# Side jobs of the MLP moved to earlier units of the weight pipeline

**Trace summary.** How to read it: one execution, slowest core, us unless ns; L and a number is a source line. 1 busy time by engine, 2 the same in 40 slices (tenths; PEclk the granted TensorE clock), 3 DMA queues, 4 the chain that set the end, 5 groups by cost and what they waited for, 6 DMA issues and landing times.

```text
span 2440.1 us, 31272 instructions
## 1 busy us (share of the span) xinstructions
PE 2410.9 (99%) x11503; PEld 2005.7 (82%) x11503; DVE 1903.4 (78%) x2079; ACT 1337.6 (55%) x1600; POOL 259.4 (11%) x394
## 2 busy tenths in 40 slices
PE   8999999999999999999999899999999999999999
PEld 7888888888888888878878788888888878878877
DVE  5788888875579888888888666666688888888797
ACT  5556665554456455455556555555555555564563
POOL 1011111111011000000011111101200010010010
PEclk9999999999999999999999999999999999999999
DMA  7777777767778668577677665555886677677684
GB/s 207 225 223 228 229 225 228 226 216 238 219 240 254 205 217 257 181 234 223 214 234 231 194 215 188 181 179 180 258 258 219 217 231 216 224 229 223 195 254 160
DMA packets 288112, 535.36 MB, mean 219 GB/s; under 512 B 22319, under 2 KB 55441, under 8 KB 286977
## 3 DMA queue, kind: packets, MB, share of 16 engines
q1 hardware_dynamic: 264736, 457.87, 59.4%
q0 software_dynamic: 22976, 75.91, 11.1%
q10 hardware_dynamic: 288, 0.11, 0.0%
HBM read 498.09 MB, written 35.72 MB: 219 GB/s over the span
## 4 chain that ended last, share of the span: by engine, by line
PE 63%; issue 26%; DMA 5%; DVE 3%; POOL 2%; ACT 1%; SPq 0%; POOLq 0%; ACTq 0%
PE acc L514 9%; PE acc L516 9%; PE acc L515 9%; PE acc L689 7%; PE acc L690 7%; PE acc L691 7%; DMA spread<-work 4%; POOL work L2036 2%; PE aux L514 2%; PE aux L515 2%; PE aux L516 2%; PE aux L530 1%; PE aux L531 1%; PE aux L529 1%; PE aux L715 1%
## 5 line engine op out<-in xcount | busy, mean ns | idle before, releaser
L1081 ACT ACTIVATE w_hi<-w_raw 128x1024 fp32r<-128x1024 f32 x392 | 413.2, 1058 | 404.5 <-PE acc L691 326.9
L689 PE MATMUL acc<-w_hi,stationary 128*128 128x512 f32 x1564 | 610.1, 390 | 10.6 <-DVE w_lo L1616 10.6
L1310 DVE TENSOR_TENSOR w_lo<-w_raw,w_hi 128x1024 fp32r<-128x1024 f32 x353 | 427.8, 1220 | 241.9 <-ACT w_hi L890 241.3
L690 PE MATMUL acc<-w_lo,stationary 128*128 128x512 f32 x1564 | 608.7, 389 | 0.0
L691 PE MATMUL acc<-w_hi,stationary 128*128 128x512 f32 x1564 | 608.5, 389 | 0.0
L1616 DVE TENSOR_TENSOR w_lo<-w_raw,w_hi 128x1024 fp32r<-128x1024 f32 x392 | 476.2, 1219 | 162.1 <-ACT w_hi L1081 156.9
L890 ACT ACTIVATE w_hi<-w_raw 128x1024 fp32r<-128x1024 f32 x353 | 370.2, 1058 | 310.7 <-PE acc L516 156.7
L514 PE MATMUL acc<-w_hi,stationary 128*128 128x512 f32 x960 | 379.4, 395 | 0.0
L516 PE MATMUL acc<-w_hi,stationary 128*128 128x512 f32 x960 | 374.0, 390 | 0.0
L515 PE MATMUL acc<-w_lo,stationary 128*128 128x512 f32 x960 | 373.8, 389 | 0.0
L689 PEld LDWEIGHTS acc<-w_hi,stationary 128*128 128x128 f32 x1564 | 293.5, 188 | 77.1 <-DVE w_lo L1616 16.6
(11 more groups left out here) (245 smaller groups left out, 2901.0 us busy)
## 6 DMA issues: line engine op xcount, KB each, us to landing
w_raw<-in_w_up SPq DMA_DIRECT2D x200, 512.0 KB
w_raw<-in_w_down SPq DMA_DIRECT2D x192, 512.0 KB
w_raw<-in_ssm_w_in SPq DMA_DIRECT2D x129, 512.0 KB
w_raw<-in_ssm_w_out SPq DMA_DIRECT2D x64, 512.0 KB
work<-in_w_down SPq DMA_DIRECT2D x64, 512.0 KB
w_raw<-in_w_kv SPq DMA_DIRECT2D x64, 512.0 KB
work<-in_w_up SPq DMA_DIRECT2D x56, 512.0 KB
spread<-work POOLq DMA_DIRECT2D x44, 512.0 KB, 5.1
```

The source lines that it names most:

```text
L689: pe.matmul(o, xh, hi[:, k], start=starts[t] and k == 0, stop=False)
L690: pe.matmul(o, xh, lo[:, k], start=False, stop=False)
L1081: a.activation(whi[:, unit % RING, :], raw[:, slot, :], ACT.Copy).then_inc(sem("hi_made"), 1)
L1310: v.tensor_tensor(wlo[:, s, :], raw[:, pos.raw_slot(off), :], whi[:, s, :].bitcast(F32), ALU.subtract).then_inc(sem("lo_made"), 1)
```

**Timings so far.**

- time, median of 3: 2440.69 us (2439.33 to 2441.86)
- profiled execution: 2441.86 us, its span 2440.1 us
- TensorE busy: 2410.9 us (99%)
- VectorE busy: 1903.4 us (78%)
- ScalarE busy: 1337.6 us (55%)
- DMA: mean 219 GB/s
- granted TensorE clock: 0.999

**Task.**

```python
def sq_relu_mlp(h, w_up, w_down):
    return jnp.square(jax.nn.relu(h @ w_up)) @ w_down

def reference(...):
    h = x
    for l in range(DEPTH):
        ...                                   # mixer or attention, with its residual
        h = h + sq_relu_mlp(rms_norm(h, mlp_norm_w[l]), w_up[l], w_down[l])
    return h
```

**Patch.** It moves side jobs to other unit indices, on ScalarE (first hunk) and on VectorE, in both MLPs. `late` is pair 1 of chunk 0. No operation is added or left out.

```diff
@@ ScalarE, mlp
-                                if j == (8 if late else 7):
+                                if j == (8 if late else 5):
                                     up_hi(c, 0)
-                                if j == (10 if late else 9):
+                                if j == (10 if late else 7):
                                     sums_hi(4, 2 + c, sums[0])
-                                if j == 14:
+                                if j == 11:
                                     up_hi(c, 1)
                             if p == 2:
-                                if j == 3:
+                                if j == 4:
                                     relu(c, 3)
-                                if j == 6:
+                                if j == 5:
                                     up_hi(c, 2)
-                                if j == 14:
+                                if j == 12:
                                     up_hi(c, 3)
                             if p == 3 and c == 3 and after is not None:
-                                if j in (3, 6, 16):
-                                    resid_squares({3: 0, 6: 1, 16: 2}[j], R + 12 + {3: 1, 6: 2, 16: 3}[j])
-                                if j in (12, 15):
-                                    resid_hi(j // 15, T_carry + j // 15 + 1, after)
-                            if j == (12 if late else 11 if p == 1 else 9):
+                                if j in (2, 4, 16):
+                                    resid_squares({2: 0, 4: 1, 16: 2}[j], R + 12 + {2: 1, 4: 2, 16: 3}[j])
+                                if j in (8, 11):
+                                    resid_hi(j // 10, T_carry + j // 10 + 1, after)
+                            if j == (12 if late else 9):
                                 ...
                                 first_form(start, made, free, n)
@@ VectorE, mlp
-                            if j == 3:
+                            if j == 2:
                                 t2(made)
@@ VectorE, mlp, p == 1
-                                if j == (8 if late else 7):
+                                if j == (8 if late else 5):
                                     up_sums(c)
                                     up_lo(c, 0)
-                                if j == (11 if late else 10):
+                                if j == (11 if late else 8):
                                     sums_lo(4, 2 + c, sums[0])
-                                if j == 14:
+                                if j == 11:
                                     up_lo(c, 1)
                             if p == 2:
-                                if j == 2:
+                                if j == 3:
                                     add_half(layer, 1, start - 1)
-                                if j == 4:
+                                if j == 5:
                                     turn_up(c, 3)
-                                if j == 6:
                                     up_lo(c, 2)
-                                if j == 14:
+                                if j == 12:
                                     up_lo(c, 3)
                             if p == 3:
                                 if j in (1, 3):
                                     add_down(layer, c, j // 2, R, start - 3 + j)
-                                if carry and j in (2, 5):
-                                    turn_resid(j // 3, R + 13 + j // 3, T_carry + j // 3 + 1)
-                                if carry and j in (12, 15):
-                                    resid_lo(j // 15, T_carry + j // 15 + 1, after)
-                            if j == (13 if late else 12 if p == 1 else 10):
+                                    if carry:
+                                        turn_resid(j // 2, R + 13 + j // 2, T_carry + j // 2 + 1)
+                                if carry and j in (8, 11):
+                                    resid_lo(j // 10, T_carry + j // 10 + 1, after)
+                            if j == (13 if late else 10):
                                 add_forms(start, made)
```

**Estimate beforehand.** TensorE was taken as the bound in the two MLPs, with VectorE late at its waits. Plus 0.7 us a pair six times made 4 us, for 2444.5 us, between 2437 and 2450.

**After the run.** Run time went up by 2.3%.

The changed kernel took 2496.22 us (median of 4, 2494.32 to 2500.48) against 2440.68 us; the ratio is 1.023, 95% interval 1.0212 to 1.0248. It is slower by 55.5 us. The profiled execution took 2500.51 us, its span is 2498.8 us, the mean granted TensorE clock 0.991.

What follows compares the result with a forecast made beforehand.

Steps and rivals of the forecast that it cites:

- the sum: Pair 1, chunks 1 to 3 of each layer: waits with restarts 2.5 us for 1.8, plus 0.7 six times, 4 us.
- the token sums and `up_lo` delay unit 6: Pair 1, chunks 1 to 3: four token sums and the 1.22 us `up_lo` now precede unit 6, a wait of 0.7 us.
- the sums of the forms delay unit 11: Pair 1, chunks 1 to 3: four sums of 0.69 us now precede unit 11, which waits some 1.4 us.
- the waits that go: Pair 1, chunks 1 to 3: old TensorE waits of 0.61 and 0.71 us, about 1.8 us a pair with restarts.
- the moved t2: Pair 1: t2 goes up from j=3 into idle time, taking 1.13 us off 2.04 us idle before the sixth unit.
- The extra 0.2 us that was foreseen for unit 9: Pair 1, chunks 1 to 3: unit 9 waits some 0.2 us where it waited 0.61.
- The end of layer 0: VectorE, busy without a break up to the unit with TensorE's 2.15 us wait, ends at the same time; nothing gained.
- a loss of 0.5 us: Chunk 0: 0.5 us may be lost.
- The side for faster: TensorE finds units 6 and 11 in time, both old waits vanish six times, time 2430; chance of faster 0.17.

**Why the prediction was wrong.**

**The main cause.** The split of the fourth up block in pair 2 was moved from unit 14 to unit 12, and the turn that sends its data off from unit 4 to unit 5. The split then stands ahead of the landing of its own data, and the in-order ScalarE waits there (7.46 us in chunk 1 of layer 0) with the weights of the next four units ready behind it; TensorE waits 2.5 to 5.4 us for unit 13 in every one of the eight chunks and then runs on at half clock. Pair 2 grew by 4.6 to 8.2 us, 52.2 us in all, of 58.7 us between the profiled spans. With the split alone back at unit 14 the kernel took 2448.53 us; with everything in place but the split reading data that had landed long ago, 2451.93; with the turn alone back at unit 4, 2454.5; against 2496.22 for the change and 2440.68 before (2441.77 and 2441.10 beside these runs).

**The step that failed** was that the sum had no term for pair 2. The prediction took the delays from VectorE's and ScalarE's work and from the order in which it stands, and let all work move earlier. In pair 2 the turn, with the adding and the relu ahead of it, goes one unit later, and for the data that come back through DRAM the prediction had no time of landing at all. The transfer was not costed, and this was nearly the whole miss: 52.2 us in pair 2, where the forecast was 51.7 us too low.

The trace of the kernel before tells how much room there was. In chunk 1 of layer 0 the last of the four loads was issued at 951.0 and landed 4.9 us later (the transfers of `spread` between 940 and 962):

```profile
L2036 POOL DMA_DIRECT2D work<-spread x4: 582/584/597, 949.2 to 951.0; - x4
DMA to landing us min/median/max: 4.1/4.8/4.9
```

That is at 955.9, 4.3 us ahead of the split at 960.18. With the change ScalarE came to the split 4.0 us earlier in the pair, and the data landed 7.7 us later in it (26.4 us after its start in place of 18.7): 4.3 less 4.0 less 7.7 makes a wait of some 7.4 us, and it was 7.46. In six other chunks the room was 2.0 to 3.4 us, and in chunk 0 of layer 1 there was none: there the split waited for its data before the change already.

```profile
1864.78 1.06 ACT L1115 ACTIVATE stationary<-work 128x1024 fp32r<-128x1024 f32 x1 [1.74 <-DMA work<-spread]
```

**No separate price for either half.** The split moved alone cost 3.8 us; the turn moved without the split left pair 2 within 0.19 us. Together they cost 52 us in pair 2. The turn ends 2.2 us later in the pair, but the data land some 6 to 8 us later in seven of the eight chunks. With the loads of the next pair's Strassen tiles cut to an eighth of their bytes and nothing else changed, the transfer took 10.7 us in place of 16.8 in chunk 1 and the kernel 2449.24 us: these loads make the late transfer as slow as it is. The Trainium skill, "DMA: Bandwidth & Descriptors", section "Rules for kernel authors", says that transfers issued from different engines run on the same 16 DMA engines and interleave; the two times agree with that. Why the transfer that is issued earlier loses less to them was not tested. In chunk 1 it has two of these loads beside it (issued at 945.81 and 952.62), and the third goes out after its landing (958.51); in the changed kernel the third goes out at 970.31, some 4 us ahead of the landing.

**The clock** was no part of the prediction either. With the waits of 2.5 us and more in pair 2 the clock fell, in all eight chunks: in chunk 1 of layer 0 it was granted at 0.50, which is the level of 1.2 GHz, for the 3 us that began 1 us after TensorE went on, and unit 13 took 1.74 us more. The sum over the eight pairs is 14.7 us. Behind the wait of 1.27 us in pair 1 the clock stayed at 1.00, and the unit took 0.13 us more.

**What held.** In pair 1 of chunks 1 to 3 the prediction let the token sums and `up_lo` delay unit 6, and the sums of the forms delay unit 11, by 0.7 and 1.4 us, for 0.7 us a pair net of the waits that go. Measured: waits of 0.63 and 1.27 us, and 0.54 to 0.63 us a pair, 3.5 us in all. Both sides of that sum were some 0.3 us too small (1.8 us lost in such a pair before and 2.5 after; measured against 42.16 us it is 2.1 to 2.2 and 2.7 to 2.8), which cancels in the difference. The rows of VectorE in that pair after the change (split of unit 5; first token sum; `up_lo`; unit 6; second sum of the forms; unit 11):

```profile
909.96 1.23 DVE L1616 TENSOR_TENSOR w_lo<-w_raw,w_hi 128x1024 fp32r<-128x1024 f32 x1 [2.04 <-ACT w_hi L1081]
...
912.27 0.38 DVE L1657 TENSOR_TENSOR work<-work 128x256 f32<-128x256 f32 x1
...
913.70 1.22 DVE L1697 TENSOR_TENSOR stationary<-work,stationary 128x1024 fp32r<-128x1024 f32 x1
914.83 1.22 DVE L1622 TENSOR_TENSOR w_lo<-work,w_hi 128x1024 fp32r<-128x1024 f32 x1
...
924.12 0.69 DVE L1648 TENSOR_TENSOR work<-aux,work 128x512 f32<-128x512 f32 x1
...
926.17 1.23 DVE L1616 TENSOR_TENSOR w_lo<-w_raw,w_hi 128x1024 fp32r<-128x1024 f32 x1
```

Unit 6 is ready at 916.05 and TensorE takes it at 916.10; unit 11 at 927.40, taken at 927.45. Unit 5 indeed comes 1.13 us earlier in its pair (6.89 us after the pair's start in place of 8.02), but the idle time ahead of it is 2.04 us as before: the moved t2 filled idle time further ahead (0.36 us in place of 1.50 ahead of unit 3). The extra 0.2 us that was foreseen for unit 9 did not come.

**The end of layer 0** came out at nothing, as forecast, but by luck: the forecast was that the work, in another order, ends at the same time. In the last pair the waits of 0.39, 0.67 and 2.15 us became four of 1.76, 0.65, 0.67 and 1.78, the pair lost 1.88 us, and the entry of the attention won 1.95. Chunk 0, where a loss of 0.5 us was held possible, lost 1.72 in its two pairs 1.

**The side for faster**, that both old waits of pair 1 vanish, did not happen in any pair: they moved to other units.

**Open**: in pair 2 of chunk 0 in layer 1 TensorE still waits when the turn stands early and the split is at unit 12 (2.35 us with the split moved alone, 3.48 us in the changed kernel with the turn back), where the other seven do not. The data land late there in the kernel before too, 24.8 us after the pair's start where the others have 18.7 to 21.0, and the store alone takes 7.0 us to land in place of some 4. Why it does is not shown.

**What to carry to other kernels.**

Where an in-order engine serves two streams, a job that needs data from a DMA may not be moved ahead of their landing: the work to move is free, but its wait holds up all that stands behind it. Ask of every moved job what it waits for, when that landed, and how far away the next use of the blocked engine is; a row without a wait says that there was room, not how much; the landing of the transfer beside the use says how much, and it has to be read in every chunk, as the tightest one had none. Moving the producer later and the consumer earlier uses the same room twice, so neither half tells the price of both.

**What the runs showed of the hardware.**

- A wait of TensorE can cost more than it lasts: the eight waits in pair 2 were 35.3 us together, and the units behind them took 14.7 us more. Behind the wait of 3.96 us matmuls of 128x512 started 0.43 us apart for some 3 us, and 0.23 us apart at full clock; the unit behind waits of 2.35 us (the split moved alone) to 5.43 us took 1.45 to 2.56 us more. The Trainium skill, "TensorE: Matmul & The Clock Gate", section "Wait — 56ns, not 53.3ns?", has 426.7 and 215.7 ns between such matmuls at the two levels; the trace agrees at the lower one, and at the upper one it shows 0.23 us, which decides here.
- The same 512 KB through DRAM and back, issued 2.2 to 2.8 us later in a pair, landed some 6 to 8 us later in seven of eight chunks; in the eighth, where they landed late before, it was 0.3 us.
